# Experts' row sums: four slots of 32 tokens in one gather, 128x32 stationaries on column strips

## What was changed

A gather now brings, for 32 tokens, four slots each (partition q*32+p holds token p, slot of group q), for all tiles. The router's indices and gates go to HBM and come back in that order (pack). A tile is four strips of 32 tokens with 32 slots each. h2 must then stand four times on the partitions: for tiles 0 to 3 it is loaded so, for 4 to 8 TensorE copies it with a 0/1 matrix into PSUM banks 4 to 7, alternately. A slot's sum is two matmuls (128x32 stationary, 512 columns) on column strips 0 and 1, or 2 and 3 for odd slots; accumulators alternate between two banks, ScalarE copies strips 0 and 1 out (taken) and VectorE adds 2 and 3 (joined). VectorE's row sums and the sample's final fold are gone, and the late router uses banks 2 and 3 alone.

```diff
@@ -1076,14 +1076,13 @@
 RING = 7
 DIAGS = 4
 HELD = FRONT
+RAW = 2
 LAG = 3
 BEHIND = 2
 ROUTE_FROM, ROUTE_STEP, ROUTE_LONG = 4, 30.5, 52.5
 PROJECT_AT, DELTA_AT, ATTEND_AT, ROUTE_AT = 115, 221, 334, 477
-EVERY = ((PROJECT_AT, DELTA_AT, 4, (0, 1, 2)), (DELTA_AT, ATTEND_AT, 4, (0,)), (ATTEND_AT, NSLOT * FRONT, 3, (0,)))
-
-
-QUARTERS = [(r, h, slice(64 * r, 64 * r + 64), slice(64 * ((r + h) % 2), 64 * ((r + h) % 2) + 64)) for h in range(2) for r in range(2)]
+STRIP = 32
+STRIPS = [(j, slice(STRIP * j, STRIP * j + STRIP)) for j in range(4)]
 
 
 class Between:
@@ -1692,19 +1687,41 @@
             self.load_weights(sp, b)
         yield at(114)
         sp.wait_ge(r["stored"], 16 * (rt + 1))
+        self.pack(sp, rt)
+
+    def pack(self, sp, rt):
+
+        g, r = self.g, self.r
+        if rt >= HELD:
+            sp.wait_ge(self.experts.f["coef"], number(rt - HELD + 1, 0))
+        some(sp, r["packed"], 128 * rt)
         sp.wait_ge(r["idx_ready"], rt + 1)
+        sp.dma_start(g["idx_scratch"][rt], g["idx"][:, rt % RAW, :]).then_inc(r["idx_out"], 16)
+        sp.wait_ge(r["idx_out"], 16 * (rt + 1))
+        self.packed(sp, rt, g["idx_by_strip"], g["idx_scratch"])
         sp.wait_ge(r["gate_ready"], rt + 1)
+        sp.dma_start(g["gate_scratch"][rt], g["gate"][:, rt % RAW, :]).then_inc(r["gate_out"], 16)
+        sp.wait_ge(r["gate_out"], 16 * (rt + 1))
+        self.packed(sp, rt, g["gate_by_strip"], g["gate_scratch"])
+
+    def packed(self, sp, rt, to, scratch):
+
+        of = SLOTS[rt] // STRIP
+        for q, tokens in STRIPS:
+            rows = scratch[rt, 0:of * STRIP, q * STRIP:(q + 1) * STRIP].rearrange("(s p) c -> p s c", p=STRIP)
+            sp.dma_start(to[tokens, rt % HELD, 0:of * STRIP].rearrange("p (s c) -> p s c", s=of), rows).then_inc(self.r["packed"], 16)
 
     def rows_of(self, sp, grp):
         sp.dma_start(self.rows[:, :, :], self.g["modrows"][grp:grp + 1, S2:S2 + 2].rearrange("o v c -> o (v c)").partition_broadcast(P).rearrange("p o (v c) -> p (o v) c", v=2)).then_inc(self.r["rows"], 16)
 
     def sync(self, sp):
         g, r = self.g, self.r
-        for rt in self.routed:
+        behind = int(self.routed[0] < FRONT)
+        for n, rt in enumerate(self.routed):
             some(sp, r["stored"], 16 * kept_rows(rt - 1))
             some(sp, r["hT_psum"], rt)
             if from_router(rt - 1):
-                sp.wait_ge(self.experts.f["h2_psum"], self.experts.in_psum_to(rt - 1))
+                sp.wait_ge(self.experts.f["h2_kept"], rt - FRONT)
             sp.dma_start(self.h2r[:, :], g["x1_scratch"][rt]).then_inc(r["x1_in"], 16)
             if rt == self.routed[0]:
                 self.first_loads(sp)
...
-        def start_tile(t):
-
-            if from_router(t):
-                return
+        def strip_rows(u):
+
+            t, n = divmod(u, 4)
             pool.wait_ge(r["stored"], 16 * kept_rows(t))
-            if t >= 2:
-                pool.wait_ge(f["dotted"], number(t - 2, SLOTS[t - 2]))
-            if not group(t):
-                pool.dma_start(g["h2e"][:, t % 2, :], g["h2_scratch"][t]).then_inc(self.h2_in[t % 2], 16)
-                return
-            k = SLOTS[NT]
-            for q in range(4):
-                pool.dma_start(g["h2e"][q * LS:(q + 1) * LS, t % 2, :], g["h2_scratch"][t, 0:LS]).then_inc(self.h2_in[t % 2], 16)
-            pool.wait_ge(r["idx_ready"], t + 1)
-            pool.wait_ge(r["gate_ready"], t + 1)
-            for q in range(4):
-                pool.dma_start(g["idx_s"][q * LS:(q + 1) * LS, :], idx[0:LS, t % HELD, q * k:(q + 1) * k]).then_inc(f["packed"], 16)
-                pool.dma_start(g["gate_s"][q * LS:(q + 1) * LS, :], gate[0:LS, t % HELD, q * k:(q + 1) * k]).then_inc(f["packed"], 16)
+            some(pool, f["dotted"], STRIP * (u - 1))
+            for _, tokens in STRIPS:
+                pool.dma_start(g["h2e"][tokens, u % 2, :], g["h2_scratch"][t, n * STRIP:(n + 1) * STRIP]).then_inc(self.h2_in[u % 2], 16)
 
         def gather(c):
             t, n = (NT, c - number(NT, 0)) if c >= number(NT, 0) else divmod(c, NSLOT)
-            if n == 0 and group(t):
-                pool.wait_ge(f["packed"], 16 * 8)
-            elif n == 0:
-                pool.wait_ge(r["idx_ready"], t + 1)
-            at = g["idx_s"][:, n:n + 1] if group(t) else idx[:, t % HELD, n:n + 1]
-            self.v_free(pool, c - RING)
+            if n == 0:
+                pool.wait_ge(r["packed"], 128 * (t + 1))
+            some(pool, f["v_used"], c - RING + 1)
             pool.indirect_dma_start(out=g["uvbuf"][:, c % RING, :], out_offset=None, in_=d["peer_uv"],
-                                    in_offset=bass.IndirectOffsetOnAxis(ap=at, axis=0)).then_inc(self.uv_in[c % RING], 16)
-
-        def tiles():
+                                    in_offset=bass.IndirectOffsetOnAxis(ap=idx[:, t % HELD, n:n + 1], axis=0)).then_inc(self.uv_in[c % RING], 16)
+
...
@@ -2120,85 +2116,75 @@
 
         t, lo, hi = self.steps[k]
         f, g, fi = self.f, self.g, k - 1
-        SK = g["PS"][:, :, :].rearrange("p b c -> p (b c)")
-
-        def diagonal(n):
-            c = number(t, lo + n)
-            of = slice(lo + n, lo + n + 1)
-            by = g["gate_s"][:, of] if group(t) else g["gate"][:, t % HELD, of]
+
+        def slot(n):
+            c = number(t, n)
+            of = slice(n, n + 1)
+            if n == 0:
+                act.wait_ge(self.r["packed"], 128 * (t + 1))
             act.wait_ge(f["dotted"], c + 1)
             act.activation(g["acts"][:, of], g["dots"][:, of], ACT.Gelu).then_inc(f["gelu"], 1)
             act.wait_ge(f["gelu"], c + 1)
-            act.activation(g["coef"][:, of], g["acts"][:, of], ACT.Copy, scale=by).then_inc(f["coef"], 1)
-            if not on_dve(c):
-                at = self.on_pe(c) - 1
-                act.wait_ge(f["coef"], c + 1)
-                if at == 0:
-                    act.wait_ge(f["ident2"], 1)
-                some(act, f["v_used"], at - DIAGS + 1)
-                act.activation(g["diag"][:, at % DIAGS, :], g["ident2"][:, :], ACT.Copy, scale=g["coef"][:, of]).then_inc(f["diag"], 1)
-
-        def slot(n):
-            if n == 0 and in_psum(t):
-                some(act, f["dotted"], number(t, 0))
-                if from_router(t):
-                    act.wait_ge(self.r["h2_ready"], t + 1)
-                    rows = self.router.h2r[:, :]
-                else:
-                    act.wait_ge(self.h2_in[t % 2], self.h2_loads(t))
-                    rows = g["h2e"][:, t % 2, :]
-                act.activation(g["PS"][:, self.HBANK:self.HBANK + 2, :].rearrange("p b c -> p (b c)"), rows, ACT.Copy).then_inc(f["h2_psum"], 1)
-            if n == 0 and group(t):
-                act.wait_ge(f["packed"], 16 * 8)
-            elif n == 0:
-                act.wait_ge(self.r["gate_ready"], t + 1)
-            diagonal(n)
+            act.activation(g["coef"][:, of], g["acts"][:, of], ACT.Copy, scale=g["gate_by_strip"][:, t % HELD, of]).then_inc(f["coef"], 1)
+            act.wait_ge(f["coef"], c + 1)
+            if c == 0:
+                act.wait_ge(f["fold1"], 2)
+            some(act, f["v_used"], c - DIAGS + 1)
+            act.activation(g["diag"][:, c % DIAGS, :], g["fold"][:, 0:STRIP], ACT.Copy, scale=g["coef"][:, of]).then_inc(f["diag"], 1)
+
+        def taken():
+            for u in range(self.strips(t)):
+                yield STRIP * (u + 1) + LAG + 1.2
+                c = number(t, STRIP * u)
+                act.wait_ge(f["v_used"], c + STRIP)
+                if u == 0:
+                    some(act, f["square"], t)
+                for j in range(2):
+                    last = act.activation(g["yacc"][u * STRIP:(u + 1) * STRIP, j * 512:(j + 1) * 512], g["PS"][STRIPS[j][1], c // STRIP % 2, :], ACT.Copy)
+                last.then_inc(f["taken"], 1)
 
...
     def tensor(self, pe, k):
         t, lo, hi = self.steps[k]
         f, g, PS = self.f, self.g, self.g["PS"]
 
-        rows = t is not None and any(on_dve(number(t, n)) for n in range(SLOTS[t]))
-
         def weighted(n):
-            n = lo + n
             c = number(t, n)
-            if on_dve(c):
-                return
-            at = self.on_pe(c)
-            pe.wait_ge(f["diag"], at)
+            pe.wait_ge(f["diag"], c + 1)
             pe.wait_ge(self.uv_in[c % RING], 16 * (c // RING + 1))
-            if n == 0:
-                some(pe, f["taken"], t)
-            for r, h, tokens, out in QUARTERS:
-                last = pe.matmul(PS[out, r, :], g["diag"][tokens, (at - 1) % DIAGS, :], g["uvbuf"][tokens, c % RING, D + h * 512:D + (h + 1) * 512],
-                                 start=(n == 0), stop=(n == SLOTS[t] - 1 and not rows))
-            if n == SLOTS[t] - 1 and rows:
-                pe.wait_ge(f["summed"], self.on_dve(c))
-                for r, h, tokens, out in QUARTERS:
```

(188 more changed lines are left out.)

22 lines of the change are left out of this document (5 added, 17 removed).

## What the kernel has to compute

```python
def peer(x, lp):
    ...
    eidx = jnp.take_along_axis(cand_i, pos, axis=-1)
    gate = jax.nn.softmax(top_s, axis=-1)
    u = jnp.take(u_tab, eidx, axis=0)
    act = jax.nn.gelu(jnp.einsum('thkd,td->thk', u, xb).astype(F32), approximate=False)
    coef = (gate * act).astype(xb.dtype)
    vv = jnp.take(v_tab, eidx, axis=0)
    return jnp.einsum('thk,thkd->td', coef, vv)
```

## Where the time went without the edit

| what | value |
|---|---|
| median of 3 runs | 3946.1 us (3943.34 to 3946.84) |
| the profiled execution, its span | 3936.0 us |
| PE / PEld busy | 72% / 33% |
| DVE / ACT / POOL busy | 63% / 38% / 31% |
| DMA moved | 1303.86 MB, mean 331 GB/s |
| gathers (q0) | 1120.64 MB, 71.1% of 16 engines' span |
| chain that ended last | DMA 32%, PE 25%, DVE 13%, ACT 6% |

### One profiled run, no edit

The page is one execution under the profiler, slowest core; times in us unless marked ns, Lnnn a source line. Parts: engine busy times, 40 slices in busy tenths (PEclk is TensorE's granted clock), DMA queues, the critical chain, the costliest instruction groups (busy, mean ns, idle before and its releaser), DMA issues.

```text
span 3936.0 us, 44810 instructions
## 1 busy us (share of the span) xinstructions
PE 2827.2 (72%) x14811; PEld 1309.3 (33%) x14811; DVE 2461.3 (63%) x5383; ACT 1515.0 (38%) x4412; POOL 1202.4 (31%) x1160
## 2 busy tenths in 40 slices
PE   7989688378769876874577766487677667668665
PEld 2437444244245423551233334041132124114110
DVE  0336345479879557885777675756656756755664
ACT  2223232234347324543465442433443343343333
POOL 0003100233444323333322232333433333333342
PEclk9999799688789888996788887586677678668766
DMA  9233332899999799889987889899999999999997
GB/s 354 104 140 112 123 139 84 319 374 351 383 387 394 309 349 383 302 319 355 372 303 266 295 337 363 337 417 415 421 413 413 421 416 413 422 421 418 413 385 308
DMA packets 235103, 1303.86 MB, mean 331 GB/s; under 512 B 25862, under 2 KB 30238, under 8 KB 98683
## 3 DMA queue, kind: packets, MB, share of 16 engines
q0 software_dynamic: 156016, 1120.64, 71.1%
q1 hardware_dynamic: 75146, 170.27, 11.7%
q10 hardware_dynamic: 3712, 10.09, 0.7%
HBM read 1270.18 MB, written 35.05 MB: 332 GB/s over the span
## 4 chain that ended last, share of the span: by engine, by line
DMA 32%; PE 25%; DVE 13%; ACT 6%; issue 4%; POOL 1%; SPq 1%; another core or an unknown queue 0%; DVEq 0%; ACTq 0%; POOLq 0%
DMA uvbuf<-in_peer_uv,idx 26%; PE PS L2193 9%; DVE uvbuf L2230 6%; PE PS L1815 4%; PE PS L2550 4%; DMA uvbuf<-in_peer_uv,idx_s 2%; PE PS L1490 2%; DMA wq<-in_peer_wq 1%; DVE yacc L2216 1%; PE PS L2547 1%; PE PS L1801 1%; PE PS L1462 1%; DMA ckeys<-rest_scratch 1%; POOL uvbuf L2059 1%; ACT dots L2132 1%
## 5 line engine op out<-in xcount | busy, mean ns | idle before, releaser
L2059 POOL DMA_INDIRECT uvbuf<-in_peer_uv,idx x1024 | 1096.3, 1071 | 1988.2 <-PE PS L2193 1697.8
L2193 PE MATMUL PS<-uvbuf,diag 64*64 64x512 f32 x7240 | 1259.5, 792 | 488.6 <-ACT diag L2139 463.4
L2230 DVE SCALAR_TENSOR_TENSOR uvbuf<-uvbuf,PS 128x1024 f32<-128x1024 f32 x544 | 664.2, 1221 | 531.0 <-DMA uvbuf<-in_peer_uv,idx 475.4
L2230 DVE SCALAR_TENSOR_TENSOR uvbuf<-uvbuf,h2e 128x1024 f32<-128x1024 f32 x512 | 621.4, 1220 | 298.8 <-DMA uvbuf<-in_peer_uv,idx 297.6
L2130 ACT ACTIVATE dots<-dots 128x1 f32<-128x1 f32 x1056 | 213.5, 202 | 1509.9 <-DVE uvbuf L2230 1507.9
L2193 PEld LDWEIGHTS PS<-uvbuf,diag 64*64 64x64 f32 x7240 | 242.1, 161 | 1221.7 <-ACT diag L2139 1031.4
L1815 PEld LDWEIGHTS PS<-h2T,wq 128*128 128x128 f32 x2304 | 289.9, 200 | 211.8 <-issue 166.9
L1815 PE MATMUL PS<-h2T,wq 128*128 128x128 f32 x2304 | 328.5, 293 | 42.8 <-ACT h2T L1755 22.8
L2139 ACT ACTIVATE diag<-ident,dots 128x64 f32<-128x64 f32 x905 | 314.8, 348 | 49.0 <-PE PS L2193 19.6
L2132 ACT ACTIVATE dots<-dots,gate 128x1 f32<-128x1 f32 x1024 | 301.2, 294 | 33.3
L483 PE MATMUL PS<-w_in_sb,hT 128*128 128x512 f32 (+1 forms) x512 | 202.1, 553 | 3.7 <-DVE hT L508 2.7
(11 more groups left out here) (446 smaller groups left out, 3234.4 us busy)
## 6 DMA issues: line engine op xcount, KB each, us to landing
wq<-in_peer_wq SPq DMA_DIRECT2D x12, 2048.0 KB, 36.5
uvbuf<-in_peer_uv,idx POOLq DMA_INDIRECT x1024, 11.3
w_in_sb<-in_w_in SPq DMA_DIRECT2D x7, 2048.0 KB, 18.5
wst<-in_w_in SPq DMA_DIRECT2D x7, 2048.0 KB, 27.1
wada<-in_w_ada SPq DMA_DIRECT2D x5, 2048.0 KB, 14.6
wq<-in_w_ada SPq DMA_DIRECT2D x5, 2048.0 KB, 10.8
sh<-pre_scratch SPq DMA_DIRECT2D x12, 768.0 KB, 5.7
wout<-in_w_out SPq DMA_DIRECT2D x2, 4096.0 KB, 24.3
```

The costliest lines, as they stand in the source:

```text
L2059: pool.indirect_dma_start(out=g["uvbuf"][:, c % RING, :], out_offset=None, in_=d["peer_uv"], in_offset=bass.IndirectOffsetOnAxis(ap=at, ax ...
L2193: last = pe.matmul(PS[out, r, :], g["diag"][tokens, (at - 1) % DIAGS, :], g["uvbuf"][tokens, c % RING, D + h * 512:D + (h + 1) * 512], sta ...
L2230: dve.scalar_tensor_tensor(g["uvbuf"][:, c % RING, 0:D], g["uvbuf"][:, c % RING, 0:D], 1.0, h2, ALU.mult, ALU.mult, accum_out=g["dots"][:, ...
```

## A guess before measuring

DMA transfers were taken to bound the kernel from the fifth tile on, with engines and waits setting part of the pace before. The terms -50 - 11 + 22 + 12 = -27 us gave 3919 us, range 3850 to 3980.

## On the chip

New time over old: 1.0216, so slower.

The kernel became slower: 4030.5 us (median of 4 runs, 4029.12 to 4032.29) against 3945.3 us (3943.34 to 3946.84), a ratio of 1.0216 with a 95% interval of 1.0201 to 1.023, or 85 us more. The profiled execution after has a span of 4029.9 us, 93.9 us over that of before.

The account below looks back on a forecast made before the run.

Parts of the forecast that it names:

- TensorE takes those slots over. ... 512 slots cost what 376 do today.: Early tiles: four passes on two strips need about 0.9 us, up to 1.3, so TensorE's cost stays the same.
- The row sums of that stage: Slots 115 to 220: 67 row sums leave VectorE, mostly where DMA is full already, so no gain was counted.
- the 80 later sums: After slot 220: 80 row sums leave VectorE, 103 us of its work; half counted, 50 us gained.
- Packing: Re-ordering through HBM: 11 us lost at each of the first and fifth tiles' gathers, 22 us together.
- The saving at the last tile: Last tile: its packing, 10.8 us on the gather's path, is moved ahead; counted as 11 us gained.
- That from the fifth tile on only late gathers matter: From the fifth tile: transfers bound, DMA share 1.01; VectorE or TensorE changes are worth nothing unless a gather gets late.
- The 12 us for the tokens' rows h2: Tiles 0 to 3: h2 rows arrive fourfold, 18 us of transfers; with small packing packets 12 us lost.
- The way to slower that was named: VectorE's relief gives nothing, packing delays gathers of tiles 5 to 8 some 8 us each: about 3995 us; slower 0.30.

## Review

### Why the prediction was wrong

Forecast were 3919 us, from 27 us gained; measured are 85 us lost. A slot is one gather of 128 expert rows and the work on them, of which the last step adds the weighted rows up (the row sum). The kernel works through 1056 slots in order, 128 to a tile, and between slots 115 and 220 the input projection's matmuls are woven in. A pass is one matmul record of the trace. **The main cause: the row sums that left VectorE went to TensorE in the stage of the projection, where TensorE was already busy for 247 of 267 us.** With only the 71 row sums of slots 115 to 220 moved to TensorE in the kernel before, it took 3995.8 us in place of 3949.4 (ratio 1.0123), and its trace shows 52 us arising between slots 144 and 224, as the 53 us of the kernel after; with 55 of them given back to VectorE in the kernel after, it took 3990.5 us in place of 4030.5 (ratio to the kernel before 1.0102 in place of 1.0216).

- *"TensorE takes those slots over. ... 512 slots cost what 376 do today."* This step failed, in two ways. First, the price. In the early tiles 527 slots took TensorE 565 us, where 484 were forecast. With all row sums on TensorE and nothing else changed, the kernel before took 639.0 us for 532 slots there, 1.20 us each against 1.07: the new form won back some 70 of the some 150 us that the move added, and was to win back all. Its four passes were counted at 0.9 us, up to 1.3 at the lower clock; they took 1.05 us at the full clock and up to 1.92 where the granted clock was 0.53 (850 to 857 us). The old price of 1.29 us was an average from 690 to 2560 us, at granted clocks down to 0.70. Between projection passes at the full clock the eight passes of a slot took 1.09 us (64x64 quarters), and the four of the new form 1.05 us (128x32 strips). A pass alone takes 0.435 us there, so of the quarters more than three ran side by side, of the strips fewer than two: halving the passes brought almost nothing. The two strips that a slot leaves free are for the next slot, which comes only after eight passes of the projection. Where two slots do meet, outside that stage, strips do both in the time of one; quarters, in the kernel before with all sums on TensorE, do not. The kernel after, then that one:

```profile
843.01 1.07 PE L2170 MATMUL PS<-uvbuf,diag 128*32 128x512 f32 x8
```

```profile
828.99 1.95 PE L2193 MATMUL PS<-uvbuf,diag 64*64 64x512 f32 x16
```

The Trainium skill (TensorEngine Tiling (Array Packing), Available Configurations) counts four independent tiles for 64x64 as for 128x32. The measured times agree: four quarters of one slot use all of them (1.09 us), two strips half (1.05 us), and two neighbouring slots in strips all (1.07 us).
- Second, busy time was added up without asking where it lies. Moved into the projection's stage, the sums gave TensorE 66 us more work from slot 144 to 220: 60 us of their own passes, and the projection's passes that they interrupt took longer. Only 11 us fitted into TensorE's gaps, and the stage became 55 us longer. Where it had no gap at all, four slots went from 14.96 to 18.48 us, 1.17 us for each of the three moved. Two passes one after the other at 0.435 us (13.93 us / 32) are 0.87 of that. The other 0.3 us is spent around the change from full width to strips and back (eight projection passes take 3.63 us when interrupted, 3.48 us in a run). The Trainium skill (TensorEngine Tiling (Array Packing), Key Properties) says that a change of the tiling mode drains TensorE. The 0.3 us fit that; that a drain is what they are is not shown.
- The row sums of that stage (67 by the prediction's count, 71 in the kernel) were said to lie where DMA is full, so that taking them off VectorE is worth nothing there. Not the full truth even for VectorE: DMA's share of 0.98 was read from 1090 to 1290 us, and over the stage from slot 144 on it was 0.89, while TensorE was busy for 92%. That nothing is won was right; that nothing is lost did not follow.
- For the 80 later sums 50 us were counted as gained, half of VectorE's 103. They brought about 9: with all 151 sums moved the kernel before took 3986.7 us (3976.1 to 3988.9), with only the first 71 moved 3995.8 us (3993.5 to 3999.9).
- Packing, the re-ordering of indices and gates through HBM, was given 11 us each at the first and the fifth tile and 11 us saved at the last. The mechanism was right, the cost too small. GpSimd waited for re-ordered gates at each of the last five tiles, 73.1 us in all, 27.7 us of it at the fifth, where it had waited 11.1 us. Without the trip the kernel took 4000.4 us (ratio 1.0143), 29 us less, against the 22 put on the two tiles. Part of it sits where nothing was forecast: in slots 0 to 112 the kernel lost 12 us with the trip and 5 us without it. The saving at the last tile came, 10 us.
- That from the fifth tile on only late gathers matter was right. The next three tiles' starts slipped by 11 us more in all, by 3 us without the trip. That slot 512 started 101 us late and slot 1055 no later, 99.5 us, is no sign that nothing was lost: the last tile's saving made up for it.
- The 12 us for the tokens' rows h2, which now stand four times on the partitions, were not measured by themselves. They are part of some 15 us that stay when both other losses are undone.
- The way to slower that was named, 3995 us, had the packing and a VectorE whose relief is worth nothing. It lacked the cost of the moved work itself, the largest term.

With both undone, 55 sums back and no trip, the kernel took 3958.4 us against 3946.3 (ratio 1.0037): the two account for some 70 of the 85 us.

### What to carry to other kernels

Before moving work to another engine, look at the receiver's busy share in the very stage where the work lands, not over the run: here TensorE's 72% over the run was 92% where most of the 71 sums arrived, and 100% in part of it. A matmul form that halves the passes wins where the tiles it leaves free are filled by the next matmul in program order (two neighbouring slots took 1.07 us); between full-width matmuls a slot of two strips cost as much as one of four quarters (1.05 and 1.09 us). A re-ordering that goes through memory must be ready as early as the buffer ring runs ahead, or it ends up on the path of the first transfer of each tile, as in the 73.1 us that the last five tiles' gathers waited here.

### What the runs showed of the hardware

At the full clock, four passes of 128x32 stationaries on two column strips took 1.05 us, eight on four column strips 1.07 us, and eight passes of 64x64 quarters 1.09 us. An excursion from full-width matmuls to strips and back cost about 0.3 us beyond its passes.
